# Casting transfers for the recurrent block's high weight halves, and a split of two gate pairs

**Profiler page.** One profiled execution on the slowest core, in us unless ns is written; L12 is line 12 of the kernel. 1 busy time (PEld: TensorE's weight loads), 2 busy tenths in 40 slices (PEclk: granted clock), 3 DMA queues, 4 the chain that ended last, 5 costly groups with the idle time before them and its releaser, 6 DMA issues.

```text
span 1546.4 us, 25487 instructions
## 1 busy us (share of the span) xinstructions
PE 1512.0 (98%) x9222; PEld 1485.0 (96%) x9222; DVE 1126.0 (73%) x1750; ACT 664.5 (43%) x961; POOL 140.1 (9%) x212
## 2 busy tenths in 40 slices
PE   9999999999979999999999999999999999999998
PEld 8999999989979999999999999998779999999998
DVE  4798888879987877689887777986997575344442
ACT  4533342369965333332343333225655553333321
POOL 0001000000120000001000000100742000000000
PEclk9999999999989999999999999999999999999999
DMA  9576676623433656667556556763222134344421
GB/s 376 208 250 211 230 244 222 197 69 104 155 100 105 216 182 194 201 222 235 176 177 190 190 184 224 244 192 114 79 82 89 49 109 150 123 135 137 151 93 41
DMA packets 68281, 257.08 MB, mean 166 GB/s; under 512 B 7584, under 2 KB 8608, under 8 KB 67968
## 3 DMA queue, kind: packets, MB, share of 16 engines
q1 hardware_dynamic: 48944, 187.57, 36.5%
q0 software_dynamic: 18512, 67.58, 13.4%
q10 hardware_dynamic: 768, 1.19, 0.2%
HBM read 253.68 MB, written 2.63 MB: 166 GB/s over the span
## 4 chain that ended last, share of the span: by engine, by line
PE 88%; DVE 6%; ACT 3%; issue 2%; POOL 0%; DVEq 0%; ACTq 0%; POOLq 0%
PE bank L573 26%; PE bank L575 25%; PE bank L574 25%; DVE tmp_a L1583 2%; DVE h_lo L1602 1%; ACT w_hi_sb L1022 1%; PE wide L875 1%; DVE w_lo_sb L1495 1%; PE bank L586 1%; PE bank L652 1%; PE bank L897 0%; DVE wide L1514 0%; PE bank L707 0%; PE wide L684 0%; ACT rgs L1274 0%
## 5 line engine op out<-in xcount | busy, mean ns | idle before, releaser
L1022 ACT ACTIVATE w_hi_sb<-raw 128x1024 fp32r<-128x1024 f32 (+3 forms) x308 | 344.2, 1122 | 475.8 <-PE bank L575 451.6
L573 PE MATMUL bank<-h_hi,w_hi_sb 128*128 128x384 f32 x1567 | 530.0, 338 | 3.5 <-DVE tmp_a L1707 1.3
L1495 DVE TENSOR_TENSOR w_lo_sb<-raw,w_hi_sb 128x1024 fp32r<-128x1024 f32 (+3 forms) x308 | 402.4, 1307 | 171.9 <-ACT w_hi_sb L1022 169.2
L575 PE MATMUL bank<-h_hi,w_lo_sb 128*128 128x384 f32 x1567 | 527.3, 337 | 0.0
L574 PE MATMUL bank<-h_lo,w_hi_sb 128*128 128x384 f32 x1567 | 527.2, 336 | 0.0
L573 PEld LDWEIGHTS bank<-h_hi,w_hi_sb 128*128 128x128 f32 x1567 | 295.3, 188 | 7.8 <-DVE w_lo_sb L1495 2.9
L574 PEld LDWEIGHTS bank<-h_lo,w_hi_sb 128*128 128x128 f32 x1567 | 295.4, 188 | 0.0
L575 PEld LDWEIGHTS bank<-h_hi,w_lo_sb 128*128 128x128 f32 x1567 | 295.1, 188 | 0.0
L573 PE MATMUL bank<-a_hi,w_hi_sb 128*128 128x384 f32 x704 | 236.9, 336 | 1.5 <-DVE a_lo L1718 1.5
L574 PE MATMUL bank<-a_lo,w_hi_sb 128*128 128x384 f32 x704 | 236.6, 336 | 0.0
L575 PE MATMUL bank<-a_hi,w_lo_sb 128*128 128x384 f32 x704 | 236.6, 336 | 0.0
(11 more groups left out here) (322 smaller groups left out, 1583.7 us busy)
## 6 DMA issues: line engine op xcount, KB each, us to landing
raw<-in_ffn_in SPq DMA_DIRECT2D x176, 512.0 KB, 3.8
ada_raw<-in_ada_w POOLq DMA_DIRECT2D x128, 512.0 KB, 3.6
raw<-in_ffn_out SPq DMA_DIRECT2D x64, 704.0 KB, 4.3
raw<-in_rg_in SPq DMA_DIRECT2D x20, 512.0 KB, 3.6
ada_first<-in_ada_w SPq DMA_DIRECT2D x8, 1024.0 KB, 17.5
raw<-in_rg_out SPq DMA_DIRECT2D x8, 640.0 KB, 3.8
raw<-in_gla_qk SPq DMA_DIRECT2D x8, 512.0 KB, 3.8
raw<-in_gla_v SPq DMA_DIRECT2D x8, 512.0 KB, 3.3
```

Of the source, the lines that this page charges most:

```text
L573: pe.matmul(out, w_hi_sb[:, slot, w], hi[k], start=start and j == 0, stop=False)
L575: last = pe.matmul(out, w_lo_sb[:, slot, w], hi[k], start=False, stop=stop and j == len(ks) - 1)
L1022: A(w_hi_sb[:, s, 0:w], raw[:, s, 0:w], ACT.Copy).then_inc(w_hi, 1)
L1495: V.tensor_tensor(w_lo_sb[:, s, 0:w], raw[:, s, 0:w], w_hi_sb[:, s, 0:w].bitcast(F32), ALU.subtract).then_inc(w_split, 1)
```

**Timings so far.**

| what | value |
|---|---|
| median of 3 runs | 1546.97 us (1546.51 to 1548.39) |
| the profiled execution's own time | 1548.09 us |
| its span | 1546.4 us |
| TensorE matmul busy | 1512.0 us (98%) |
| VectorE busy | 1126.0 us (73%) |
| ScalarE busy | 664.5 us (43%) |
| GpSimd busy | 140.1 us (9%) |
| mean DMA rate | 166 GB/s |
| mean granted TensorE clock | 0.991 |

**Reference program.**

```python
def rglru_scan(xc, w_a, b_a, w_i, b_i, lam, h0, reverse):
    xb = xf.reshape(bsz, t_len, RG_BLOCKS, RG_BLOCK)
    r = jax.nn.sigmoid(jnp.einsum('btnk,nkj->btnj', xb, w_a) + b_a)
    gi = jax.nn.sigmoid(jnp.einsum('btnk,nkj->btnj', xb, w_i) + b_i)
    log_a = -RG_C * r * jax.nn.softplus(-lam)
    a = jnp.exp(log_a)
    u = jnp.sqrt(-jnp.expm1(2.0 * log_a)) * (gi * xf)
    ...  # h = a * h + u over the tokens

def rglru_mixer(h, w_in, conv_w, conv_b, ...):
    gate_br, x_br = jnp.split(h @ w_in, 2, axis=-1)
    xc = centred_dwconv(x_br, conv_w, conv_b)
    y_f, s_f = rglru_scan(xc, ..., False)
    y_b, s_b = rglru_scan(xc, ..., True)
    y = (y_f + y_b) * jax.nn.gelu(gate_br)
    return y @ w_out, ...
```

**Modification.** From the ninth weight block of the recurrent block to the last of its output projection (28 blocks), GpSimd issues a second transfer of the same weights from HBM, with the fp32r high half as its destination, so that the transfer casts; ScalarE's copy is left out, and VectorE waits for both transfers. The transfer waits until TensorE has freed the slot. GpSimd's `low_y` for channel blocks 0 to 2 is placed between the transfers, for 3 to 9 ahead of the last four. On TensorE the gates of block 0 are done ahead of ("x", 5) and those of block 1 after it; the gates of block 8 ahead of ("b", 9), those of block 9 after it. In `RG_SEQ` ("x", 5) and ("g", 0) change places.

```diff
-RG_SEQ = [("x", 0), ("x", 1), ("x", 2), ("x", 3), ("x", 4), ("g", 0), ("x", 5), ("b", 0), ("g", 2), ("x", 6),
+RG_SEQ = [("x", 0), ("x", 1), ("x", 2), ("x", 3), ("x", 4), ("x", 5), ("g", 0), ("b", 0), ("g", 2), ("x", 6),
...
+HALF_AHEAD_OF = {("x", 5): 0, ("b", 9): 8}
...
+CAST_FROM = 2 * RING
+CAST = range(BASE["rg"] + CAST_FROM, BASE["rg_out"] + DC)
+LOW_Y_AFTER = [17, 22, 24]
...
+            def cast_block(n):
+
+                s, at = n % RING, BASE["rg"] + n
+                pool.wait_ge(w_used, at - RING + 1)
+                w = w_hi_sb[:, s, 0:WIDTH[at]]
+                if n >= len(RG_SEQ):
+                    src = d["rg_out"][n - len(RG_SEQ)]
+                elif RG_SEQ[n][0] == "g":
...
+                else:
+                    src = d["rg_in"][2 * RG_SEQ[n][1] + (RG_SEQ[n][0] == "b")]
+                pool.dma_start(w, src).then_inc(w_cast[s], 16)
...
                 if f == 0:
-                    for m in range(RC):
-                        low_y(m)
+                    for n in range(CAST_FROM, len(RG_SEQ) + DC):
+                        if n == len(RG_SEQ) + RING:
+                            for m in range(3, RC):
+                                low_y(m)
+                        cast_block(n)
+                        if n in LOW_Y_AFTER:
+                            low_y(LOW_Y_AFTER.index(n))
...
+            def gate_tiles(mm):
+
+                n = block_of(mm)
+                pe.wait_ge(w_split, BASE["rg"] + n + 1)
+                pe.wait_ge(xc_ready, mm + 1)
+                at = 4 * (mm - RG_SEQ[n][1])
+                for t, out in enumerate((6, 7, 4, 5)):
+                    if mm and t == 0:
+                        pe.wait_ge(gate_read, 4 * mm)
+                    if mm and t == 2:
+                        pe.wait_ge(rg_p, mm)
...
             for n, (kind, m) in enumerate(RG_SEQ):
                 if n < RING:
                     continue
+                if (kind, m) in HALF_AHEAD_OF:
+                    gate_tiles(HALF_AHEAD_OF[kind, m])
                 pe.wait_ge(w_split, base + n + 1)
                 if kind == "g":
                     for mm in gates_of(m):
...
+                        if mm not in HALF_AHEAD_OF.values():
+                            gate_tiles(mm)
                     continue
...
+                if n in CAST:
+                    return
+                if n == CAST[-1] + 1:
+                    act.sem_inc(w_hi, len(CAST))
                 act.wait_ge(w_loaded[s], off * 16 + 16 * (n // RING + 1))
...
-                dve.wait_ge(w_hi, off * 2 * RING + (n + 1))
+                if n in CAST:
+                    dve.wait_ge(w_loaded[s], 16 * (n // RING + 1))
+                    dve.wait_ge(w_cast[s], 16 * ((n - CAST[0]) // RING + 1))
+                else:
+                    dve.wait_ge(w_hi, off * 2 * RING + (n + 1))
```

More of the change, by code:

```diff
@@ L311, in build @@
         rg_kept = sem("rg_kept")
+        w_cast = [sem(f"w_cast{s}") for s in range(RING)]
         rg_sum = sem("rg_sum")
@@ L534, in low_y @@
                                         ALU.subtract).then_inc(rg_yready, 1)
+            def cast_block(n):
[5 more added lines that the diff above has]
+                elif RG_SEQ[n][0] == "g":
+                    m = RG_SEQ[n][1]
+                    g = len(gates_of(m))
+                    w = w.rearrange("p (a k) -> p a k", a=g)
+                    src = d["rg_gates"][m:m + g].rearrange("a p k -> p a k")
+                else:
+                    src = d["rg_in"][2 * RG_SEQ[n][1] + (RG_SEQ[n][0] == "b")]
+                pool.dma_start(w, src).then_inc(w_cast[s], 16)
             n_ada = ADA_START
@@ L758, in _ @@
             arriving(base, range(DC), h_chunks, hhi_ready, h_ready, DC, DC - 1, bank, RING - 1)
+            def gate_tiles(mm):
[8 more added lines that the diff above has]
+                        pe.wait_ge(rg_p, mm)
+                    last = tile(bank[out][:, 0:T], n % RING, [0], [xc_hi[:, mm % 3, :]], [xc_lo[:, mm % 3, :]],
+                                True, True, at + t)
+                    if t == 3 and mm == gates_of(RG_SEQ[n][1])[-1]:
+                        last.then_inc(w_used, 1)
+                    else:
+                        last.then_inc(gate_done, 1)
             for n, (kind, m) in enumerate(RG_SEQ):
```

**After the run.** New time over old: 1.0048, so close to no change.

The changed kernel takes 1555.55 us (median of 5 runs, 1554.49 to 1557.52); the kernel before took 1548.23 us (median of 5; the table ahead has three of them). The ratio is 1.0048, with a 95% interval of 1.0037 to 1.0059: slower by about 7.4 us. The profiled execution has a span of 1553.9 us, against 1546.4 us.

A forecast was written before the change was run, and what follows sets the result against it. The prediction took TensorE to set the pace in the recurrent block, about 330 to 485 us. Its terms, -6.5 - 2.5 + 0.8 + 3 + 1.5 = -3.7 us, gave 1543.3 us, range 1537.5 to 1551.

The forecast's parts named there:

- the waits of TensorE on ScalarE: Gates of blocks 1 and 9 in the recurrent block: 7.7 us of waits, of which 6.5 us would be saved.
- the 1.5 us: Recurrent block: VectorE, 92% busy and not relieved, would hold back y, costing about 1.5 us.
- The clock term: After the gate waits: skipping 3.2 us at clock 0.50 (1.2 GHz) twice would gain 2.5 us.
- The first blocks of the output projection, 0.8 us more: Last weights before the output projection: the wait would grow from 5.7 to about 6.5 us.
- The fifth block, 3 us: Output projection: freeing, casting and splitting take about 6.5 us, three 1.0 us tails cover it; 3 us new wait.
- Landing times like plain loads, 3.6 to 3.8 us: Casting transfers of weight blocks: issue to landing 3.6 to 3.8 us, plus the 1.3 to 1.5 us split.
- The rival that the prediction named as its strongest: Converting transfers at half speed, landing in 7 to 8 us; output projection starves, 1553 us; any slower result given 0.22.

**Why the prediction was wrong.**

**The main cause.** The casting transfers made VectorE and TensorE wait, and the relief that they brought to ScalarE was worth nothing, because VectorE was as full: from 400 to 440 us it was busy 39.08 of 40 us before the change, ScalarE 38.84. With ScalarE down to 30.94 us in the best of the kernels with transfers, VectorE still had 38.73 and the output projection started no earlier (100.7 us from the first gate tile, 100.2 without transfers). With the transfers alone the kernel was slower by a ratio of 1.0050 (1.0029 to 1.0072), as much as with the whole change (1.0048); with the new order of the gates alone it was level (0.9995). Two places account for 4.8 of the 7.4 us: with both mended that much came back. The last four blocks of the output projection cost 4.5 us in the trace: 2.80 us of waiting for a transfer that can only be asked for once the slot is free, and by estimate about 1.6 us at a mean granted clock of 0.60 behind it. With those four copied by ScalarE again the output projection took 46.1 us, not 51.0 (46.4 before), and the kernel 1551.86 us. And GpSimd, in order, waited 9.73 us for y of one channel block before it issued the next transfers; VectorE then stood 2.6 us, its idle time from 400 to 440 us rose by 3.0 us, and the output projection started 2.9 us later than before. With the low halves of y placed where their operand is ready, and the four blocks put back as well, the kernel took 1548.80 us against 1546.80. The first of the two places is shown outright; the share of the second is less sure, since its start times scatter by 1 to 2 us between executions.

**The step that failed: the waits of TensorE on ScalarE were taken as the prize (6.5 us, and 2.5 us of clock).** The waits did go, 7.7 us to none. But the new order of the gates alone, which cut them to 2.4 us, gained 0.8 us with an interval that holds zero. The prediction named TensorE as the engine that sets the pace, from a stretch (355 to 400 us) in which it was busy throughout; both waits lie outside it. It had VectorE at 92% busy there, took 1.5 us off for that, and did not look at 400 to 440 us, where VectorE had 0.92 us to spare and nearly the whole gain had to come off. TensorE, arriving early, waited for VectorE's list: its waits for low weight halves rose from 6.3 to 9.6 us. The form in which the 1.5 us were put, TensorE held back by late y, shows in no trace. The clock term fell too (2.5 us for two stretches, where the row of 3.2 us at 0.50 gives 1.6 us for one): with the gates alone the granted clock was 0.97, 0.90 and 0.98 in the stretches from 340 to 400, 440 and 485 us, against 0.97, 0.91 and 0.97 before.

**Left out: what stands between the transfers in GpSimd's list.** The diff puts waits for y ahead of transfers. The sum had no term for it; the output projection began 2.9 us later than before (2.2 counted from the first gate tile). Moving the low halves of y to where they are ready brought 2.9 us with all transfers kept (1.0048 to 1.0029) and 2.0 us with the last four blocks put back (1.0030 to 1.0017); the intervals overlap a little in each of the two, and both point the same way.

**The first blocks of the output projection, 0.8 us more.** The wait was 7.27 us, 1.52 more than the 5.75 before. Its last transfer did not set its end: VectorE started the last low half at 440.44 without waiting for it, straight after the work for the last gates, which stands ahead of it in its list. But by the chain of waits the transfer had landed only about 0.1 us before, so it would have allowed little more, and VectorE had waited 0.34 and 0.39 us for the two transfers before it.

**The fifth block, 3 us.** The mechanism was right and the wait was 2.80 us; the term missed the 1.6 us of half clock behind it.

**Landing times like plain loads, 3.6 to 3.8 us.** In the median they were 4.6 us for 512 KB and 5.8 us for 640 KB (6.7 for the one gate block of 512 KB), and the plain loads beside them slowed as well, 3.8 to 4.7 us. The rival that the prediction named as its strongest, transfers at half speed that land in 7 to 8 us, did not come; that its 1553 us lies near the measured time is luck.

**Open.** With both places mended the kernel is still 3.4 us (by the ratios, 1.0017 and 0.9995) above the one without transfers. 2.4 us of VectorE's waits in its profile are for transfers; the profiled execution (1546.58 us) was among its fastest, so the trace may not show the rest. Whether the doubled DMA traffic or the late request causes it was not separated: no run asked for a transfer before TensorE had freed its slot, or moved the bytes without making VectorE wait for them.

**What to carry to other kernels.**

Before you relieve an engine, look at how full the others are in the same 40 us: here VectorE had 0.9 us to spare in 40, moving 8 us off ScalarE or filling TensorE's gaps won no more than that, and a wait given to VectorE came out as later time (3.0 us of idle time, an output projection 2.9 us later). A transfer issued by an engine that also computes goes out when that engine's list reaches it: put computing whose operand comes late behind the transfers that are needed sooner, but not several in a row beside VectorE's subtractions. Once a slot is free, and with the raw block loaded, a copy and its split take 2.8 us here (1.27 and 1.49); a transfer and its split took 5.9; at a stage's end, where the slots come free together, keep the copy.

**What the runs showed of the hardware.**

A VectorE subtraction of 128x1280, 1.47 us alone, took 5.29 us beside four GpSimd subtractions in a row (3.84 us). GpSimd's own subtraction of 128x384 took 1.0 us at the least; while VectorE was busy it took up to 2.31 us in the changed kernel (at 409.68 us) and 2.65 us in the kernel before (at 413.95 us).

A transfer that casts from fp32 to fp32r landed a little later than a plain load of the same size in the stretch from 340 to 520 us: 4.6 us against 4.4 us for 512 KB of input weights, 5.8 against 4.7 for 640 KB, 6.7 against 4.1 for the one gate block of 512 KB. The Trainium skill, "DMA: Bandwidth & Descriptors", section "Issuing engines are not separate DMA queues", says that transfers of all issuing engines run on the same 16 DMA engines and interleave; that agrees with the plain loads' rise from 3.8 to 4.7 us here.

After TensorE's waits of 2.80 and 2.95 us the first matmuls took 0.66 and 0.69 us and the granted clock was 0.60 from 468 to 472 us and 0.50 from 417 to 420; with the gates alone it was 0.57 from 428 to 432, around a wait of 2.38 us. In the changed kernel it was 1.00 in the 3 us around the waits of 0.90, 1.83 and 1.86 us, and the first matmuls behind them took 0.45, 0.45 and 0.41 us.
